# Router logits from uncentred rows, with the normalisation's weight and mean taken into the router's weights

## The chip, the cores and the metric

The kernel runs on one core of a Trainium2 chip. The metric is the device time of one execution in microseconds, lower is better. TensorE multiplies, ScalarE (ACT) and VectorE (DVE) take results out of PSUM and do the elementwise work, GpSimd (POOL) does the inverse square roots and the indirect transfers, and SyncE (SP) issues the weight loads. Each engine works through its own list in order and meets the others at semaphores.

## What is computed

The model has two layers over 512 rows of 1024 columns. Layer 0 mixes by gated linear attention, layer 1 by forgetting attention; after each mixer comes a layer norm, then a mixture of 16 experts with a router that both layers share, then a second layer norm. What bears on the change:

```
h = layer_norm(ALPHA * h + mix, ln_g[layer, 0], ln_b[layer, 0])
...
scores = softmax(xt @ router_w)          # xt: the rows of h, router_w: (1024, 16)
sel = scores + router_bias               # best group of four, then two experts in it
...
h = layer_norm(ALPHA * h + ffn, ln_g[layer, 1], ln_b[layer, 1])
```

With r the row before its norm, m its mean and s its inverse deviation, the logits are s * ((r - m) * g) @ W + b @ W. The same number is s * (r @ (g * W) - m * (sum over columns of g * W)) + b @ W.

## The kernel before, in words

The rows are held as four tiles (t = 0 to 3) of 128 rows, and the 1024 columns as eight blocks (k) of 128. A projection is a list of units: one unit is one 512-column block of the output for one tile, 24 products of 512 columns each, since every product is made of three (high times high, high times low, low times high) in `products` (L717 to L719). `unit` (L724) can do all eight k or a part of them. Weights come in pieces of 2 MB; SyncE issues piece n in `straight` (L463), which for n of 3 and more first waits until TensorE has freed an older piece. TensorE tells this by `marker` (L756, a tiny product at L758) at the end of the last unit of a piece. Piece 5 waits for the third marker, which comes at the end of unit 11; unit 12 (`U_GLA_TAIL - 4`) is the next on TensorE.

Before the mixer of layer 0 is done, a small constant is made once: b @ W for both layers. SyncE loads `shift_w` and two `shift_col` behind piece 3 (L475, L477), VectorE multiplies and reduces them (L2088, L2091), and TensorE sums over the partitions ahead of unit 14 (L1114), after waiting for VectorE.

In the output projection (units `U_GLA_TAIL + 8` on in layer 0, `U_OUT` on in layer 1) a tile has two units, p = 0 and 1. VectorE's `rows_normed` (L1642) adds the residual to each unit's result (L1649), takes statistics (L1652), and after the second unit of a tile aggregates them (L1678), centres the rows and multiplies them by the norm's weight (L1661), and then scales and shifts them (`scale`, L1694) into `Hp`, from which GpSimd stores them to DRAM (L593) for the experts' gathers. GpSimd makes the inverse deviation (L580).

The logits are made on TensorE from the centred rows: `turn_centred` (L806) transposes a tile in eight transposes (L814), ScalarE's `take_normed` copies them to `turned` (L1294), and `logits` (L818) multiplies them by the router's weights in sixteen short products (L822). For tiles 0 to 2 this lies between the units; the logits of tile 2 stand behind the last unit, and those of tile 3 in `entry_end` (L799), with products that compute nothing (`idle_products`, L797) between. The router's selection is a chain of small VectorE steps (`router`, L1723): scale the logits (L1734), add the constant (L1736), maximum, subtract (L1738), then ScalarE's exponential (L1329), then the choice (L1741 on). TensorE ranks the rows (L833, L836) and the first expert's rows are gathered (L607). SyncE loads the second gate matrix when the last rows' store has landed (L497).

Of the kernel before, what the change touches and what calls it, by code (L numbers as in the profile page):

```python
# [10 lines left out]
ALU = mybir.AluOpType  # L11
# [32 lines left out]
def yoco_trunk(nc, x, gla_w_in, gla_w_gk, gla_b_gk, gla_norm_g, gla_w_out, kv_w, forget_bias, fox_w_qg,  # L44
# [88 lines left out]
    with ctx:  # L133
# [28 lines left out]
        rw = sb("rw", [P, K, E])  # L162
# [24 lines left out]
        shift_logits = sb("shift_logits", [P, DEPTH, E])  # L187
# [27 lines left out]
        shift_sum = at(10240 + 5 * K * E + K * DEPTH * E, DEPTH, E)  # L215
# [42 lines left out]
        def onehot_of(e):  # L258
# [37 lines left out]
        rows_centred, centred_turned, centred_taken = (  # L296
            sem("rows_centred"), sem("centred_turned"), sem("centred_taken"))
# [71 lines left out]
        for p, t in OUT_ORDER:  # L369
            plan("ob", fox0 + 8 + p, (p, t), "dve")  # L370

# [80 lines left out]
        def _(sp):  # L452
# [10 lines left out]
            def straight(n0, srcs):  # L463
                for m, src in enumerate(srcs):
# [9 lines left out]
                    if n == 3:  # L474
                        sp.dma_start(shift_w, router_w.rearrange("(q k) n -> q k n", q=P)).then_inc(shift_loaded, 16)  # L475
                        for L in range(DEPTH):
                            sp.dma_start(shift_col[:, L, :], ln_b[L, 0:1, :].rearrange("a (q k) -> q (a k)", q=P)  # L477
                                         ).then_inc(shift_loaded, 16)
# [223 lines left out]
        def _(pe):  # L702
# [68 lines left out]
            def tail(L):  # L771
# [13 lines left out]
                for t in range(T):  # L785
                    pe.wait_ge(tp_dve, 2 * (4 * TP_MIX[L] + t + 1))
                    unit(u0 + 8 + 2 * t)
                    if t >= 1:
                        turn_centred(L, t - 1)
                    unit(u0 + 9 + 2 * t, frees=2 if t == T - 1 else 0)  # L790
                    if t >= 1:
                        logits(L, t - 1)
                entry_end(L)

# [11 lines left out]
            def turn_centred(L, t):  # L806
                pe.wait_ge(rows_centred, T * L + t + 1)
                if L == 0 and t == 0:
                    pe.wait_ge(tp_dve, 2 * T * (TP_MIX[0] + 1))
                for kk in range(2):  # L810
                    if L or t:
                        pe.wait_ge(centred_taken, 2 * (T * L + t) - 1 + kk)
                    for j in range(4):
                        mm = pe.transpose(ps[:, kk, j * P:(j + 1) * P],  # L814
                                          H[:, t, (4 * kk + j) * P:(4 * kk + j + 1) * P], ident[:, :])
                    mm.then_inc(centred_turned, 1)

            def logits(L, t):  # L818
                for k in range(K):
                    if k % 4 == 0:  # L820
                        pe.wait_ge(centred_taken, 2 * (T * L + t) + k // 4 + 1)
                    mm = pe.matmul(ps[:, 6, t * E:(t + 1) * E], turned[:, k, t * P:(t + 1) * P],  # L822
                                   rw[:, k, :], start=k == 0, stop=k == K - 1)
                if t == T - 1:
# [284 lines left out]
            for u in range(2 * H_A, U_GLA_TAIL):  # L1109
                if u == U_GLA_TAIL - 2:  # L1110
# [3 lines left out]
                    pe.matmul(ps[:, 6, 0:DEPTH * E], one[:, :].to_broadcast([P, P]),  # L1114
# [94 lines left out]
            for m in range(8):  # L1209
                unit(U_OUT + m, frees=2 if m == 7 else 0)  # L1210
                if m in (3, 4, 6):
                    turn_centred(1, (3, 4, 6).index(m))
                if m in (5, 6, 7):
                    logits(1, m - 5)
# [6 lines left out]
        def _(act):  # L1221
# [9 lines left out]
            def load_parameters():  # L1231
                act.dma_start(normg, gla_norm_g.to_broadcast([P, DV])).then_inc(par_loaded, 16)
                act.dma_start(rw[:, :, :], router_w.rearrange("(k p) n -> p k n", p=P)).then_inc(par_loaded, 16)
# [56 lines left out]
            def take_normed(L):  # L1290
                for t in range(T):
                    for kk in range(2):
                        act.wait_ge(centred_turned, 2 * (T * L + t) + kk + 1)
                        act.copy(turned[:, 4 * kk:4 * kk + 4, t * P:(t + 1) * P],  # L1294
                                 ps[:, kk, :].rearrange("p (k n) -> p k n", k=4)).then_inc(centred_taken, 1)
                    if t < T - 1:
                        scale_residual(L, t)
# [290 lines left out]
        def _(dve):  # L1588
# [53 lines left out]
            def rows_normed(L, order):  # L1642
# [3 lines left out]
                for u, p, t in order:  # L1646
# [21 lines left out]
                dve.wait_ge(rows_centred, T * L + T)  # L1668
                scale(N, T - 1)
# [53 lines left out]
            def router(L):  # L1723
# [537 lines left out]
```

## Time and profile before

| | |
|---|---|
| median of 3 runs | 1231.17 us (1229.59 to 1233.8) |
| profiled execution | 1230.52 us |
| span of its trace | 1228.8 us |
| granted TensorE clock, mean | 0.992 |
| TensorE busy | 1193.8 us (97%) |
| VectorE busy | 893.2 us (73%) |
| ScalarE busy | 703.7 us (57%) |

The span is what the engines' records cover; the execution's own time is 1.7 us longer. Starts of instructions are given in microseconds from the span's start. A row of the timeline names engine, line, operation and tiles; the bracket behind it is the idle time of the engine before it and what ended it. Durations of matmuls overlap, since they are pipelined: the distance from one start to the next tells what one costs in a stream.

### The profile page before, as it was taken

Reading aid. Unit: us, or ns where it says so; the run is one execution under the profiler, and the core shown is the slowest. Engines: PE = TensorE matmul, PEld = TensorE weight load, DVE = VectorE, ACT = ScalarE, POOL = GpSimd, SP = SyncE. Lnnn points to the kernel's source line nnn. Section 1 sums busy time; section 2 is a strip of 40 time slices with the busy share of each in tenths; the row PEclk is TensorE's granted clock in tenths of the full one; section 3 lists DMA queues with packets and bytes.
Section 4 is the critical chain, followed back from the end, with each engine's and each line's share of the span. In section 5 each row is a group of like instructions: output and inputs, shape, how many; then the busy total and the mean of one; then the engine's idle time right before and its main releaser. Section 6 shows DMA issues by size and latency. Waiting matters only on the chain.

```text
span 1228.8 us, 14990 instructions
## 1 busy us (share of the span) xinstructions
PE 1193.8 (97%) x5802; PEld 945.0 (77%) x5803; DVE 893.2 (73%) x1159; ACT 703.7 (57%) x866; POOL 183.9 (15%) x158
## 2 busy tenths in 40 slices
PE   7999999999999999999999999999999999999995
PEld 5787588877888888876887766768878888888873
DVE  5275555678999998989433555675679999998886
ACT  4432523357687786774333554573267778777672
POOL 1000100211132221210000000000212222122111
PEclk9999999999999999999899999999999999999998
DMA  8223021179999999987111420322289999999973
GB/s 286 71 85 122 1 103 70 52 257 411 358 368 378 368 370 377 358 340 281 69 70 52 154 86 18 103 84 88 78 314 381 373 362 376 379 367 371 370 276 137
DMA packets 66346, 281.52 MB, mean 229 GB/s; under 512 B 12854, under 2 KB 13110, under 8 KB 41698
## 3 DMA queue, kind: packets, MB, share of 16 engines
q1 hardware_dynamic: 49248, 247.55, 53.2%
q0 software_dynamic: 12288, 28.42, 8.1%
q10 hardware_dynamic: 4738, 4.57, 1.1%
q8 instruction: 47, 0.77, 0.3%
q14 instruction: 25, 0.20, 0.0%
HBM read 270.99 MB, written 25.20 MB: 241 GB/s over the span
## 4 chain that ended last, share of the span: by engine, by line
PE 83%; DMA 7%; DVE 6%; issue 2%; ACT 1%; POOL 0%; DVEq 0%; SPq 0%; ACTq 0%; POOLq 0%
PE ps L717 22%; PE ps L719 22%; PE ps L718 22%; DMA ring<-in_moe_w_up_dram 4%; PE ps L885 2%; PE ps L1168 2%; PE ps L1178 2%; DVE ring_r L1613 2%; PE ps L1191 2%; DMA ring<-in_moe_w_down_dram 1%; PE ps L894 1%; DMA ring<-in_kv_w_dram 1%; PE ps L822 1%; PE ps L1099 1%; PE ps L1087 1%
## 5 line engine op out<-in xcount | busy, mean ns | idle before, releaser
L1613 DVE TENSOR_TENSOR ring_r<-ring,ring_r 128x2048 fp32r<-128x2048 f32 x128 | 291.7, 2284 | 7.8 <-ACT ring_r L1346 7.8
L1346 ACT CAST ring_r<-ring 128x2048 fp32r<-128x2048 f32 x128 | 242.6, 1927 | 15.7 <-DMA ring<-in_moe_w_gate_dram 9.8
L718 PE MATMUL ps<-ring_r,xgT_r 128*128 128x512 f32 x528 | 205.9, 390 | 0.0
L1346 ACT CAST high_r<-ring 128x2048 fp32r<-128x2048 f32 x64 | 122.2, 1913 | 113.4 <-DMA ring<-in_moe_w_up_dram 113.4
L1613 DVE TENSOR_TENSOR ring_r<-ring,high_r 128x2048 fp32r<-128x2048 f32 x64 | 146.1, 2289 | 36.3 <-ACT high_r L1346 35.9
L613 POOL DMA_INDIRECT sum_rows<-arena,tokv x28 | 57.7, 2062 | 389.6 <-ACT arena L1399 389.6
L718 PEld LDWEIGHTS ps<-ring_r,xgT_r 128*128 128x128 f32 x528 | 99.3, 188 | 18.8
L717 PE MATMUL ps<-ring_r,xgT_r 128*128 128x512 f32 x272 | 109.1, 401 | 0.2 <-DVE ring_r L1613 0.2
L719 PE MATMUL ps<-ring_r,xgT_r 128*128 128x512 f32 x272 | 106.1, 390 | 0.0
L717 PE MATMUL ps<-high_r,xgT_r 128*128 128x512 f32 x256 | 102.9, 402 | 1.2 <-DVE xgT_r L1827 1.1
L717 PE MATMUL ps<-featT,ring_r 128*128 128x512 f32 x256 | 103.8, 405 | 0.0
L717 PE MATMUL ps<-ring_r,featT 128*128 128x512 f32 x256 | 102.4, 400 | 0.0
L1607 DVE TENSOR_TENSOR ring_r<-ring,ring_r 128x1024 fp32r<-128x1024 f32 x72 | 84.4, 1221 | 23.3 <-ACT ring_r L1259 23.3
L718 PE MATMUL ps<-ring_r,featT 128*128 128x512 f32 x256 | 100.3, 392 | 0.0
L719 PE MATMUL ps<-ring_r 128*128 128x512 f32 x256 | 100.3, 392 | 0.0
L719 PE MATMUL ps<-high_r,xgT_r 128*128 128x512 f32 x256 | 100.1, 391 | 0.0
L719 PE MATMUL ps<-featT,ring_r 128*128 128x512 f32 x256 | 100.1, 391 | 0.0
L718 PE MATMUL ps<-ring_r 128*128 128x512 f32 x256 | 99.8, 390 | 0.0
L717 PE MATMUL ps<-ring_r,hidT_r 128*128 128x512 f32 x240 | 93.8, 391 | 1.0 <-DVE ring_r L1613 1.0
L719 PE MATMUL ps<-ring_r,hidT_r 128*128 128x512 f32 x240 | 93.5, 390 | 0.0
L718 PE MATMUL ps<-ring_r,hidT_r 128*128 128x512 f32 x240 | 93.4, 389 | 0.0
L607 POOL DMA_INDIRECT arena<-h_rows,tokv x32 | 70.6, 2205 | 69.9 <-DVE tokg L1821 37.9
(288 smaller groups left out, 2118.8 us busy)
## 6 DMA issues: line engine op xcount, KB each, us to landing
ring<-in_moe_w_gate_dram SPq DMA_DIRECT2D x64, 1024.0 KB, 12.2
ring<-in_moe_w_up_dram SPq DMA_DIRECT2D x64, 1024.0 KB, 13.0
ring<-in_moe_w_down_dram SPq DMA_DIRECT2D x64, 1024.0 KB, 12.4
ring<-in_gla_w_in_dram SPq DMA_DIRECT2D x6, 2048.0 KB, 9.8
ring<-in_kv_w_dram SPq DMA_DIRECT2D x4, 2048.0 KB, 12.8
ring<-in_fox_w_qg_dram SPq DMA_DIRECT2D x4, 2048.0 KB, 8.1
ring<-in_gla_w_out_dram SPq DMA_DIRECT2D x2, 2048.0 KB, 7.8
h_rows<-arena POOLq DMA_DIRECT2D x8, 512.0 KB, 2.9
```

The lines of the kernel that those rows point to most:

```text
L607: pool.indirect_dma_start(out=dst, out_offset=None, in_=h_rows, in_offset=bass.IndirectOffsetOnAxis(ap=rows, axis=0), bounds_check=last_ro ...
L613: pool.indirect_dma_start(out=sum_rows, out_offset=bass.IndirectOffsetOnAxis(ap=rows, axis=0), in_=src, in_offset=None, bounds_check=last_ ...
L717: pe.matmul(o, left[0], right[0], start=k == 0, stop=False)
L718: pe.matmul(o, left[0], right[1], start=False, stop=False)
L719: return pe.matmul(o, left[1], right[0], start=False, stop=k == n_k - 1)
L885: mm = pe.transpose(ps[:, kk, j * P:(j + 1) * P], src[:, (4 * kk + j) * P:(4 * kk + j + 1) * P], ident[:, :])
L1168: pe.matmul(ps[:, SCORE + a, 0:(i + 1) * P], kq[rows, p % 3, 1, i * P:(i + 1) * P], kq[rows, p % 3, 0, 0:(i + 1) * P], start=True, stop=Tr ...
L1178: mm = pe.transpose(ps[:, TURNED + a, n * P:(n + 1) * P], prob[:, s % 3, a, n * P:(n + 1) * P], ident[:, :])
L1191: mm = pe.matmul(ps[a * DH:(a + 1) * DH, VALUE, n * P:S], v_b[:, n, c:c + DH], prob_t[:, a, n, n * P:S], start=n == 0, stop=n == T - 1, sk ...
L1346: act.copy(high, w).then_inc(half_high, 1)
L1607: dve.tensor_tensor(low, w, high.bitcast(F32), ALU.subtract).then_inc(w_low, 1)
L1613: dve.tensor_tensor(low, w, high.bitcast(F32), ALU.subtract).then_inc(half_low, 1)
```

## The change

The transposes take the rows as they stand after the residual's addition, one half (512 columns) at a time: the half of unit m is transposed in the middle of unit m + 1, and its products with the router's weights follow that unit. The router's weights are multiplied by the norm's weight for each layer beforehand, and the mean's part is subtracted from the logits. For this the norm's weights (`gain_rows`) are loaded by SyncE behind piece 5, transposed on TensorE ahead of unit 12, and used by VectorE. Centring now waits until both halves of a tile have been transposed. The scaling of the last tile is cut into two halves: the first ahead of the router's first step, the second behind the step that starts the exponential.

```diff
                     if n == 3:
                         sp.dma_start(shift_w, ...).then_inc(shift_loaded, 16)
...
+                    if n == 5:
+                        for L in range(DEPTH):
+                            sp.dma_start(gain_rows[L * K:(L + 1) * K, :], ln_g[L, 0:1, :].rearrange("a (k p) -> (a k) p", p=P)
                                          ).then_inc(shift_loaded, 16)
...
+        LOGITS_AFTER = ({m: (m - 1,) for m in range(1, 2 * T)}, {1: (0,), 3: (2, 1), 4: (3,), 5: (4,), 6: (5,), 7: (6,)})
...
+            def out_unit(L, u0, m):
+                unit(u0 + m, ks=range(K // 2))
+                if m:
+                    turn_rows_half(L, u0, m - 1)
+                unit(u0 + m, frees=2 if m == 2 * T - 1 else 0, ks=range(K // 2, K))
+                for n in LOGITS_AFTER[L].get(m, ()):
+                    logits_half(L, u0, n)
...
             def entry_end(L):
                 pe.wait_ge(half_high, half_count(L, 0))
                 idle_products(4, 7)
-                turn_centred(L, T - 1)
+                turn_rows_half(L, OUT_UNITS[L], 2 * T - 1)
                 idle_products(2, 7)
-                logits(L, T - 1)
+                logits_half(L, OUT_UNITS[L], 2 * T - 1)
...
+            def turn_rows_half(L, u0, m):
+                kk, t = units[u0 + m][2]
+                pe.wait_ge(*taken(u0 + m))
...
+                for j in range(4):
+                    mm = pe.transpose(ps[:, m % 2, j * P:(j + 1) * P],
+                                      H[:, t, (4 * kk + j) * P:(4 * kk + j + 1) * P], ident[:, :])
+                mm.then_inc(rows_turned, 1)
+
+            def logits_half(L, u0, m):
+                kk, t = units[u0 + m][2]
+                pe.wait_ge(rows_taken, 2 * T * L + m + 1)
+                for k in range(4 * kk, 4 * kk + 4):
...
             for u in range(2 * H_A, U_GLA_TAIL):
+                if u == U_GLA_TAIL - 4:
+                    pe.wait_ge(shift_loaded, 16 * (2 * DEPTH + 1))
+                    pe.wait_ge(z_min, T)
+                    pe.wait_ge(z_abs, T)
+                    pe.transpose(ps[:, 6, P:P + DEPTH * K], gain_rows, ident[0:DEPTH * K, 0:DEPTH * K]
+                                 ).then_inc(shift_done, 1)
                 if u == U_GLA_TAIL - 2:
                     pe.wait_ge(shift_in, 1)
...
                         dve.wait_ge(lnp_loaded, 32 * (N + 1))
+                        dve.wait_ge(rows_turned, turned_halves(L, t))
                         dve.scalar_tensor_tensor(out=H[:, t, :], in0=H[:, t, :], scalar=ln_mv[:, t, 0:1],
...
-                dve.wait_ge(rows_centred, T * L + T)
-                scale(N, T - 1)
...
                 logits = rt[11]
+                do(dve.tensor_tensor(rt[9], over_e(ln_mv[:, :, 0]), each_t(shift_logits[:, DEPTH + L, :], E), ALU.mult))
+                dve.wait_ge(rows_centred, T * L + T)
+                scale_last(2 * L, 0)
                 dve.wait_ge(rt_logits, L + 1)
                 dve.wait_ge(ln_rstd, 2 * L * T + T)
-                do(dve.tensor_tensor(logits, ps[:, 6, 0:T * E].rearrange("p (t e) -> p t e", t=T),
-                                     over_e(ln_r[:, :, 1]), ALU.mult))
+                do(dve.tensor_tensor(logits, ps[:, 6, 0:T * E].rearrange("p (t e) -> p t e", t=T), rt[9], ALU.subtract))
+                do(dve.tensor_tensor(logits, logits, over_e(ln_r[:, :, 1]), ALU.mult))
                 do(dve.tensor_tensor(logits, logits, each_t(shift_logits[:, L, :], E), ALU.add))
                 do(dve.tensor_reduce(rv[0], logits, AX.X, ALU.max))
                 dve.tensor_tensor(rt[0], logits, over_e(rv[0]), ALU.subtract).then_inc(rt_in, 1)
+                scale_last(2 * L, 1)
                 dve.wait_ge(rt_exp, L + 1)
...
-            dve.wait_ge(shift_loaded, 16 * (DEPTH + 1))
+            dve.wait_ge(shift_loaded, 16 * (2 * DEPTH + 1))
+            dve.wait_ge(par_loaded, 16 * 5)
+            dve.wait_ge(shift_done, 1)
+            gains = ps[:, 6, P:P + DEPTH * K].rearrange("p (a k) -> p a k", a=DEPTH)
             for L in range(DEPTH):
...
+                own.mark(dve.tensor_tensor(rw[:, L, :, :], rw_plain,
+                                           gains[:, L, :].unsqueeze(2).to_broadcast([P, K, E]), ALU.mult))
             own.settle(dve)
+            do(dve.tensor_reduce(shift_sum[:, DEPTH:, :], rw[:, :, :, :].rearrange("p a k e -> p a e k"), AX.X, ALU.add))
```

`scale_last(N, part)` does what `scale` does for the last tile, for half of the columns of each block. In layer 0 ScalarE's `scale_residual` of tile t - 1 now follows the copy of tile t's first half; in layer 1 those of tiles 0 to 2 follow the copies of units 3, 4 and 6.

## Rows read from the trace of the kernel before

**Rows 1.** The page, part 1: busy time, share of the span and instructions by engine.
```profile
PE 1193.8 (97%) x5802; PEld 945.0 (77%) x5803; DVE 893.2 (73%) x1159; ACT 703.7 (57%) x866; POOL 183.9 (15%) x158
```
**Rows 2.** Stretches: length, busy PE, PEld, DVE, ACT, POOL, granted clock, DMA share, GB/s.
```profile
113.00:150.00 37.00, 36.21 (x190) 18.47 (x190) 18.98 (x37) 17.57 (x53) 0.00 (x0) 1.00 0.16 58
204.00:248.00 44.00, 44.00 (x224) 37.19 (x224) 25.48 (x29) 11.65 (x11) 8.19 (x8) 1.00 0.09 37
300.00:460.00 160.00, 160.00 (x778) 133.76 (x777) 148.14 (x127) 122.82 (x106) 41.18 (x18) 1.00 1.01 369
```
**Rows 3.** Timeline at unit 12: start, duration, engine, line, operation.
```profile
89.04 0.48 PE L717 MATMUL ps<-ring_r,featT 128*128 128x512 f32 x1
89.21 0.38 SPq L458 DMA_DIRECT2D ring<-in_gla_w_in_dram  x1
...
100.87 0.41 PE L1114 MATMUL ps<-arena,one 128*128 128x32 f32 x2 [0.68 <-DVE arena L2091]
```
**Rows 4.** Transfers by tensor: count, KB each, median us from issue to landing.
```profile
ring<-in_gla_w_in_dram SPq DMA_DIRECT2D x2, 2048.0 KB, 7.8
...
ring<-in_gla_w_in_dram SPq DMA_DIRECT2D x1, 2048.0 KB, 7.9
arena<-in_ln_b_dram SPq DMA_DIRECT2D x2, 4.0 KB, 7.0
...
arena<-in_x_dram POOLq DMA_DIRECT2D x1, 0.5 KB, 2.6
```
**Rows 5.** Timeline of SyncE's queue around piece 3.
```profile
42.74 0.37 SPq L458 DMA_DIRECT2D ring<-in_gla_w_in_dram  x1
43.77 1.07 SPq L477 DMA_DIRECT2D arena<-in_ln_b_dram  x2
```
**Rows 6.** Stretch in layer 1's entry, columns as in rows 2.
```profile
904.50:907.50 3.00, 3.00 (x11) 2.29 (x10) 2.38 (x4) 0.12 (x1) 0.00 (x0) 0.50 0.66 178
```
**Rows 7.** Timeline of TensorE around a tile's transposes and logits in layer 0.
```profile
214.03 0.39 PE L719 MATMUL ps<-ring_r 128*128 128x512 f32 x1
214.26 1.03 PE L814 MATMUL ps<-ident,resid 128*128 128x128 f32 x8
215.36 0.40 PE L718 MATMUL ps<-ring_r,featT 128*128 128x512 f32 x1
...
220.36 0.39 PE L719 MATMUL ps<-ring_r 128*128 128x512 f32 x1
220.59 1.85 PE L822 MATMUL ps<-rw,turned 128*128 128x16 f32 x16
222.61 0.40 PE L718 MATMUL ps<-ring_r,featT 128*128 128x512 f32 x1
```
**Rows 8.** Chain of waits in layer 0's entry: start, duration, work.
```profile
248.06 0.70 DVE resid L1649
...
249.91 1.20 DVE resid L1661
...
251.16 1.09 PE ps L814 x8
...
254.48 0.24 DVE arena L1734
...
255.51 0.27 ACT arena L1329
...
255.80 0.23 DVE arena L1741
```
**Rows 9.** Timeline in layer 0's entry, the other engines' part.
```profile
251.64 2.21 DVE L1694 SCALAR_TENSOR_TENSOR arena<-resid,ln_r,arena 128x1024 f32<-128x1024 f32 x1 [0.54 <-POOL ln_r L580]
251.85 1.08 ACT L1294 COPY turned<-ps 128x512 f32<-128x512 f32 x2 [6.55 <-PE ps L814]
257.17 0.80 SPq L506 DMA_DIRECT2D ring<-in_moe_w_gate_dram  x2
262.68 1.13 POOL L607 DMA_INDIRECT arena<-h_rows,tokv  x1 [7.43 <-DVE tokv L1721]
```

More of the change, by code:

```diff
@@ L370, in yoco_trunk, with turned_halves @@
             plan("ob", fox0 + 8 + p, (p, t), "dve")
+        OUT_UNITS = (U_GLA_TAIL + 8, U_OUT)
+        LOGITS_AFTER = ({m: (m - 1,) for m in range(1, 2 * T)}, {1: (0,), 3: (2, 1), 4: (3,), 5: (4,), 6: (5,), 7: (6,)})
+        def turned_halves(L, t, kk=None):
+            at_m = [m for m in range(2 * T) if units[OUT_UNITS[L] + m][2][1] == t and kk in (None, units[OUT_UNITS[L] + m][2][0])]
+            return 2 * T * L + at_m[-1] + 1
         def unit_of(kind, blk):
@@ L783, in tail @@
                         transpose_tile(TP_MIX[L], s - 1, src)
[L785 to L792, printed above, removed]
-                entry_end(L)
+                for m in range(2 * T):
+                    if m % 2 == 0:
+                        pe.wait_ge(tp_dve, 2 * (4 * TP_MIX[L] + m // 2 + 1))
+                    out_unit(L, u0 + 8, m)
+                entry_end(L)
+            def out_unit(L, u0, m):
[5 more added lines that the diff above has]
+                    logits_half(L, u0, n)
             def idle_products(n, bank):
@@ L801, in entry_end @@
                 idle_products(4, 7)
[L802 removed]
+                turn_rows_half(L, OUT_UNITS[L], 2 * T - 1)
                 idle_products(2, 7)
[L804 to L821 removed]
+                logits_half(L, OUT_UNITS[L], 2 * T - 1)
+            def turn_rows_half(L, u0, m):
+                kk, t = units[u0 + m][2]
+                pe.wait_ge(*taken(u0 + m))
+                if L == 0 and m == 0:
+                    pe.wait_ge(tp_dve, 2 * T * (TP_MIX[0] + 1))
+                if m >= 2:
+                    pe.wait_ge(rows_taken, 2 * T * L + m - 1)
+                for j in range(4):
[6 more added lines that the diff above has]
+                for k in range(4 * kk, 4 * kk + 4):
                     mm = pe.matmul(ps[:, 6, t * E:(t + 1) * E], turned[:, k, t * P:(t + 1) * P],
[L823 to L824 removed]
+                                   rw[:, L, k, :], start=k == 0, stop=k == K - 1, skip_group_check=True)
+                if m == 2 * T - 1:
                     mm.then_inc(rt_logits, 1)
@@ L1113, in _ @@
                     pe.wait_ge(z_abs, T)
[L1114 removed]
+                    pe.matmul(ps[:, 6, 0:2 * DEPTH * E], one[:, :].to_broadcast([P, P]),
                               shift_sum.rearrange("p a e -> p (a e)"), start=True, stop=True).then_inc(shift_done, 1)
@@ L1209, in _ @@
             for m in range(8):
[L1210 to L1214, printed above, removed]
+                out_unit(1, U_OUT, m)
             entry_end(1)
@@ L1290, in take_normed @@
             def take_normed(L):
[L1291 to L1297, printed above, removed]
+                for m in range(2 * T):
+                    kk, t = units[OUT_UNITS[L] + m][2]
+                    act.wait_ge(rows_turned, 2 * T * L + m + 1)
+                    act.copy(turned[:, 4 * kk:4 * kk + 4, t * P:(t + 1) * P],
+                             ps[:, m % 2, :].rearrange("p (k n) -> p k n", k=4)).then_inc(rows_taken, 1)
+                    if L == 0 and kk == 0 and t:
+                        scale_residual(L, t - 1)
+                    if L == 1 and m in (3, 4, 6):
+                        scale_residual(L, (3, 4, 6).index(m))
             def scale_residual(L, t):
@@ L1667, in rows_normed, with scale_last @@
                         done.append(t)
-                dve.wait_ge(rows_centred, T * L + T)
-                scale(N, T - 1)
+            def scale_last(N, part):
+                c, t = slice(part * P // 2, (part + 1) * P // 2), T - 1
+                dve.wait_ge(ln_rstd, N * T + T)
+                if part:
+                    own.settle(dve)
+                ins = dve.scalar_tensor_tensor(out=blocks(Hp[:, t, :], K)[:, :, c], in0=dealt(H[:, t, :], K)[:, :, c],
+                                               scalar=ln_r[:, t, 1:2], in1=dealt(ln_p[:, 1, :], K)[:, :, c],
+                                               op0=ALU.mult, op1=ALU.add)
+                if part == 0:
+                    own.mark(ins)
+                else:
+                    ins.then_inc(ln_ready, 1)
             def statistics(N, t):
```

21 lines of the change are left out of this document (12 added, 9 removed).

## The prediction

> **What bounds the kernel now.** I read the page's first part, then busy time by stretch, then the waits of TensorE, then the chain of waits and the timeline at the three places that the change touches. TensorE is busy for 97% of the span, the next engine for 73% [rows 1]. The stretches say where that share is a real bound [rows 2]: in the output projection of layer 0 (204 to 248 us) TensorE is busy 44.00 of 44.00 us, and among the experts (300 to 460 us) 160.00 of 160.00. Between unit 12 and there it idles 0.68 us ahead of unit 14 [rows 3] and 0.79 us in the 37 us of the mixer's state products [rows 2]. So an instruction that is added to TensorE's list in these stretches, or a wait put there, moves everything behind it. The one place per layer where TensorE isn't the bound is the router's entry, behind the last output unit: there the chain goes through VectorE and back [rows 8], 7.74 us from 248.06, where VectorE takes up the last unit's result, to 255.80, the first step after the exponential. It occurs twice, once in each layer, with the same pieces.
>
> **The wait at unit 12.** This is the part with the largest price. Before, TensorE went from the third marker straight on to unit 12, whose first product starts at 89.04, and SyncE, released by that same marker, issued piece 5 at 89.21 [rows 3]. After, TensorE waits ahead of unit 12 for two loads that SyncE issues only behind piece 5. So the wait is at least as long as two small transfers take, and as long as a 2 MB one if they queue behind it. The trace has this very case one step earlier: piece 3 was issued at 42.74 and the two small loads of the norm's shift from 43.77 [rows 5]. Piece 3 landed after 7.9 us, at 50.6; the small ones, 4 KB each, took 7.0 us, so the second, issued some 0.5 us after the first, landed at 51.2 or so [rows 4]. They came in just behind the large one. With piece 5 taking 7.8 us [rows 4] it lands at 97.0, and the norm's weights at 97.2 to 97.6. The wait then lasts 8.2 to 8.6 us, and the small transpose behind it, priced by the product that follows VectorE's sum (0.41 us at 100.87 [rows 3], partly under its neighbour), adds 0.3. Taken: 8.7. In return the 0.68 us that TensorE waited at 100.87 for VectorE's sum goes [rows 3]: VectorE's added steps there (two products like its two old ones, one more reduction, some 1.4 us) end near 102.3, and unit 14 now starts near 108.7. Net +8.0 (7.5 to 8.5). Little of it can be taken back: TensorE idles 0.79 us between 113 and 150 and nothing from 204 to 248 [rows 2], so there is no later wait of that size that would merely start to be filled.
>
> Behind such a stop the clock may be lower. The trace shows one stretch at 0.50 of full speed (1.2 instead of 2.4 GHz), 904.5 to 907.5, behind short ranking and table products with gaps between them [rows 6]. Three microseconds at half speed cost a busy TensorE 1.5 us. No row shows a stop of 8 us in mid-kernel followed by dense products, so the price lies between 0 and 1.7; I take 1.3, since a complete stop is further from dense work than the stretch that lost the clock in rows 6. The Trainium skill ("TensorE: Matmul & The Clock Gate", Part 1) says that the slow clock is the default and that activity releases it, so that by its rule the restart is slow for certain and this term would be nearer 1.6; the trace agrees for layer 1 (0.50 at 904.5) and can't show it for unit 12. Sum of this part: +9.3 (7.5 to 10.2).
>
> **Work moved ahead of the last output unit, twice.** Before, three tiles were transposed and two multiplied with the router's weights among the units; the third tile's sixteen short products came behind the last unit, while VectorE was busy with the residual and the statistics and TensorE had nothing better to do. After, seven of the eight halves are transposed and six multiplied before that point. Prices from the stream [rows 7]: three 512-column products normally start 0.227 us apart (24 of them make a unit's 5.44 us). From 214.03 to 215.36 there are two such steps (0.45) and eight transposes, so these cost 0.88; from 220.36 to 222.61 two steps and sixteen short products, which cost 1.80. Before: 3 x 0.88 + 2 x 1.80 = 6.24. After, if halves cost half: 7 x 0.44 + 6 x 0.90 = 8.48; if each insertion pays a restart of some 0.08 (the first product behind it is that much slower): 9.0. So +2.2 to +2.8 per layer; taken +2.5. It can't be hidden, since TensorE is busy all of that stretch [rows 2]. Centring now waits until its tile's second half is transposed: 0.9 of short products, 2.7 of half a unit and 0.5 of transposes behind the unit's end, 4.2 in all, where it used to start 1.85 behind it [rows 8]. That holds VectorE 2.3 us per tile, with the scaling and the next residual queued behind it; VectorE is busy 25.48 of those 44 us, so this is under the next unit (6.8 us with its insertions), and ScalarE's copies and residual scalings likewise.
>
> **Behind the last unit, twice.** Counted from 248.06 [rows 8]. TensorE: eight short products of unit 6 (0.9), four idle products (0.9), then the last four transposes from +1.8; from the old start of transposes (251.16) to ScalarE's copy (251.85 [rows 9]) was 0.7, so they end at +2.5, where the old ones started at +3.1. The last logits are out at about +4.2, against +6.4. That would be a gain of 2.2, but VectorE isn't there: centring now waits for the transposes and starts at +2.5 instead of +1.85, ends at +3.7; the mean's product takes 0.25; then half of the last scaling (2.21 us in whole [rows 9], so 1.1) ends at +5.1. Before, that scaling lay beside the transposes and logits and cost nothing. Then the router's four old steps (1.03, from 254.48 to the exponential at 255.51 [rows 8]) and the new subtraction (0.26, like the first of these), to +6.4; then the other half of the scaling, 1.1, of which the exponential's own 0.3 is hidden beside it; the step that stood at +7.74 starts at +7.5. So -0.2 per layer. If a half of the scaling cost only what a 512-column step costs (0.70 [rows 8]) it would be -1.0; +0.1 if each half pays a start of its own.
>
> Two things hang on it. The last rows' store now starts 1.7 us later, so the second gate matrix (SyncE, 257.17 [rows 9]) is issued near 258.9 and runs into the first gather (issued 262.68), at most some 0.5 us of overlap: 0 to +0.5, taken +0.2. And TensorE's idle products behind the logits now end 2 us sooner relative to the ranking, so it stands still longer there; if the clock falls as in rows 6, the cost is up to 1.5 per layer, taken +0.2. Sum per layer: 2.5 - 0.2 + 0.2 + 0.2 = +2.7; for both +5.4 (2 x 1.2 to 2 x 4.9 with all ends at once).
>
> **Sum.** 9.3 + 5.4 = +14.7 on the profiled execution's 1230.52 (span 1228.8 plus 1.7): 1245.2. That execution lies 0.65 below the median of the runs shown, inside their spread of 4.2.
>
> **Rivals.**
> 1. *The norm's weights pass the load.* If the two small transfers don't queue behind piece 5, they take what the lone 0.5 KB transfer took, 2.6 us [rows 4], and land near 92.7. The wait is 3.7, less 0.7, and no slow clock: +3.3. With +5.4: 1239.2. Against it: the small loads behind piece 3 took 7.0. The Trainium skill ("DMA: Bandwidth & Descriptors", Queues, rings and completion order) says that completion isn't in order per issuing engine and that a transfer may use fewer than all rings, which leaves room for it; no run here shows such a case.
> 2. *The clock is lost at every weak place*: behind unit 12 and in both entries, as once in rows 6. Each entry pays 1.5 instead of 0.2, unit 12 pays 1.7: 1245.2 + 2.6 + 0.4 = 1248.2. For it: the dip at 904.5 came with less idling than there will be. Against it: the same products in layer 0 ran at full clock.
> 3. *The experts absorb it: not slower.* If the stream of weights, not TensorE, set the pace among the experts, TensorE's lateness there would be taken up by waits that exist anyway, and the time would stay near 1230.5. It decides if TensorE waits for weights by at least 15 us over the two expert stages; 300 to 460 us shows no idle at all [rows 2], so against it stands nearly everything, except that the transfers are as busy as TensorE there (share 1.01).
> 4. *The change doesn't do what it says*: the logits no longer wait for the normalisation, but the router still does, since VectorE centres and half scales ahead of the logits' first step. This is inside my sum; were the scaling to move out of the way, 2 us per layer less: 1241.
>
> **Chances.** Forecast 0.72 (own range 1241 to 1249), rival 1: 0.09, rival 2: 0.10, rival 3: 0.04, rival 4's lower time 0.05. The 8-in-10 range, 1238 to 1250, reaches to rivals 1, 2 and 4. A change of 0.3% (3.7 us) is about what can be told from none. Faster by more has no case of its own, 0.02 for what I overlook; within 0.3% is rival 3 and half as much again, 0.05; slower 0.93.
>
> **What would show it.** Right: one idle time of TensorE of about 8.5 us right behind the third marker, ended by a transfer into the arena; a lower granted clock in the next few microseconds; from the start of the first output unit to the end of the last 2.2 to 2.8 us more in each layer; a distance from the last unit to the first step after the exponential of 7.2 to 7.8; half scalings of about 1.1 us, one on each side of the exponential. Wrong: unit 12 starting before 95, an out stage no longer than before, or the experts' stage shorter by what was lost.

## The result, and the profile after

The change made the kernel slower: 1253.13 us (median of 4 runs, 1251.36 to 1256.45) against 1232.49 for the kernel before on the same chip (4 runs), a ratio of 1.0165 [1.012, 1.0209]. The forecast was 1245.2 with a range up to 1250.0: the direction was right, the size 8 us short. The profiled execution took 1251.36, span 1249.7, granted clock 0.982 (before 1230.52, 1228.8, 0.992).

The page's first part, and the three stretches that answer to [rows 2] (moved by 10, 12 and 16 us, about what the kernel is late there; columns as in rows 2):

```profile
PE 1203.7 (96%) x5803; PEld 954.7 (76%) x5804; DVE 895.6 (72%) x1168; ACT 703.8 (56%) x866; POOL 176.1 (14%) x158
```

```profile
123.00:160.00 37.00, 36.21 (x190) 18.48 (x189) 19.44 (x38) 18.04 (x53) 0.19 (x1) 1.00 0.17 58
216.00:260.00 44.00, 44.00 (x230) 37.04 (x229) 23.78 (x26) 10.28 (x10) 5.29 (x8) 1.00 0.09 36
316.00:476.00 160.00, 160.00 (x778) 133.91 (x777) 149.56 (x129) 121.43 (x105) 41.41 (x18) 1.00 0.98 368
```

TensorE is as full there as before, yet its busy time over the whole span grew by 10 us with one instruction more: products ran at half clock for longer, as the rows below show. At unit 12 the timeline of TensorE and SyncE shows the new wait, to be held against [rows 3]:

```profile
88.65 0.28 PE L772 MATMUL ps<-ident 128*128 128x2 f32 x2
...
88.95 0.38 SPq L468 DMA_DIRECT2D ring<-in_gla_w_in_dram  x1
89.38 0.85 SPq L491 DMA_DIRECT2D arena<-in_ln_g_dram  x2
...
97.10 0.28 PE L1132 MATMUL ps<-ident,arena 16*128 16x16 f32 x1 [8.18 <-DMA arena<-in_ln_g_dram]
97.31 0.80 PE L731 MATMUL ps<-ring_r,featT 128*128 128x512 f32 x1
...
102.12 0.39 PE L733 MATMUL ps<-ring_r 128*128 128x512 f32 x1
```

The marker at 88.65 was 88.90 before. The wait of 8.18 us is ended by the norm's weights, 7.7 us after the first of their two loads was issued. From 97.31 to 102.12 there are eleven product steps, 0.44 us each instead of 0.227: the clock fell during the stop and stayed down (columns as in rows 2):

```profile
91.00:94.00 3.00, 0.00 (x0) 0.00 (x0) 2.94 (x4) 3.00 (x4) 0.00 (x0) 0.63 1.02 390
...
97.00:100.00 3.00, 2.90 (x7) 2.33 (x8) 2.96 (x7) 0.00 (x0) 0.00 (x0) 0.50 0.00 0
100.00:102.00 2.00, 2.00 (x6) 1.57 (x5) 1.52 (x4) 0.00 (x0) 0.00 (x0) 0.50 0.00 0
102.00:105.00 3.00, 3.00 (x14) 2.49 (x14) 0.00 (x0) 0.00 (x0) 0.00 (x0) 0.99 0.00 0
```

In the output units the halves look like this on TensorE, answering to [rows 7] (L832 transposes a half, L840 multiplies one):

```profile
222.26 0.39 PE L733 MATMUL ps<-ring_r 128*128 128x512 f32 x1
222.49 0.60 PE L832 MATMUL ps<-ident,resid 128*128 128x128 f32 x4
222.85 0.48 PE L731 MATMUL ps<-ring_r,featT 128*128 128x512 f32 x1
...
225.46 0.39 PE L733 MATMUL ps<-ring_r 128*128 128x512 f32 x1
225.69 0.96 PE L840 MATMUL ps<-rw,turned 128*128 128x16 f32 x8
226.49 0.49 PE L731 MATMUL ps<-ring_r,featT 128*128 128x512 f32 x1
```

Behind the last unit VectorE's timeline of layer 0 answers to [rows 8, 9]; the step that stood 7.74 us behind the last take-up (L1741) is L1780 here:

```profile
260.28 0.69 DVE L1671 SCALAR_TENSOR_TENSOR resid<-resid,ps 128x512 f32<-128x512 f32 x1 [4.78 <-PE ps L733]
...
262.84 1.28 DVE L1684 SCALAR_TENSOR_TENSOR resid<-resid,ln_mv,arena 128x1024 f32<-128x1024 f32 x1 [0.71 <-PE ps L832]
...
264.29 1.28 DVE L1698 SCALAR_TENSOR_TENSOR arena<-resid,ln_r,arena 128x512 f32<-128x512 f32 x1
...
266.65 1.19 DVE L1698 SCALAR_TENSOR_TENSOR arena<-resid,ln_r,arena 128x512 f32<-128x512 f32 x1
267.77 0.20 DVE L1780 TENSOR_REDUCE arena<-arena 128x4 f32<-128x64 f32 x1
```

It comes 7.49 us behind the take-up. What follows on TensorE, with the transfers that matter (POOL's store of the last rows and first gather, SyncE's gate loads), is where the large loss lies:

```profile
264.31 4.81 PE L815 MATMUL ps<-high_r 128*128 128x512 f32 x20
...
268.14 0.58 POOL L607 DMA_DIRECT2D h_rows<-arena  x1 [5.36 <-DVE arena L1698]
...
271.16 0.18 PE L851 MATMUL ps<-picked_b,upto_b 128*128 128x16 bf16 x1 [2.05 <-DVE picked_b L1809]
...
271.18 0.80 SPq L520 DMA_DIRECT2D ring<-in_moe_w_gate_dram  x2
...
275.04 1.13 POOL L621 DMA_INDIRECT arena<-h_rows,tokv  x1 [5.80 <-DVE tokv L1756]
...
282.83 1.91 PE L903 MATMUL ps<-ident,arena 128*128 128x128 f32 x8
...
286.24 0.49 PE L731 MATMUL ps<-high_r,xgT_r 128*128 128x512 f32 x1
```

```profile
271.00:274.00 3.00, 2.84 (x24) 2.36 (x25) 2.08 (x8) 2.64 (x5) 0.00 (x0) 0.79 0.63 161
...
277.00:280.00 3.00, 3.00 (x14) 2.81 (x13) 0.16 (x1) 0.00 (x0) 0.56 (x1) 0.50 0.74 271
...
286.00:289.00 3.00, 3.00 (x14) 2.43 (x13) 3.00 (x3) 2.98 (x2) 0.51 (x1) 0.94 1.00 400
```

The idle products end at 269.1, TensorE stands still 2.05 us, and 1.5 us behind the ranking the clock goes to 0.50, from 272.7 to 286.4. The first expert's product starts 15.08 us behind the ranking; before, 10.62. The transposes at 282.83 waited for nothing: at half clock TensorE's own list had become longer than the gather. The same three places in the kernel before, with no stop ahead of the ranking:

```profile
259.21 0.18 PE L833 MATMUL ps<-picked_b,upto_b 128*128 128x16 bf16 x1
...
267.18 1.09 PE L885 MATMUL ps<-ident,arena 128*128 128x128 f32 x8 [0.80 <-DMA arena<-h_rows,tokv]
...
269.83 0.50 PE L717 MATMUL ps<-high_r,xgT_r 128*128 128x512 f32 x1 [0.63 <-DVE xgT_r L1827]
```

In layer 1, with the same stop of 2.07 us, the clock held past the ranking, and there the gather is late:

```profile
918.01 0.80 SPq L520 DMA_DIRECT2D ring<-in_moe_w_gate_dram  x2
...
921.47 1.11 POOL L621 DMA_INDIRECT arena<-h_rows,tokv  x1 [5.88 <-DVE tokv L1756]
...
927.66 1.64 PE L903 MATMUL ps<-ident,arena 128*128 128x128 f32 x8 [2.44 <-DMA arena<-h_rows,tokv]
```

The gather took 6.19 us here; in layer 0 before, 4.50 (issued 262.68, TensorE's wait ended 267.18). The clock fell only behind the wait for it, for 3.4 us, as long as the dip that the kernel before has in this entry [rows 6]:

```profile
928.00:932.00 4.00, 4.00 (x15) 3.22 (x14) 2.74 (x3) 3.25 (x4) 0.99 (x1) 0.57 0.87 280
```

All shifts of the profiled executions, stage by stage, by the same instruction in both traces:

| stage | predicted | measured |
|---|---|---|
| to the first state product (114.39, now 123.92) | +9.3 | +9.53 |
| to the last unit's take-up, layer 0 (248.06, now 260.28) | +2.5 | +2.69 |
| take-up to the ranking, layer 0 (11.15, now 10.88) | -0.2 | -0.27 |
| ranking to first expert product, layer 0 (10.62, now 15.08) | +0.4 | +4.46 |
| experts of layer 0 | 0 | -1.46 |
| mixer of layer 1 | 0 | +2.05 |
| output units, layer 1 (52.76, now 55.62) | +2.5 | +2.86 |
| take-up to the ranking, layer 1 (11.16, now 10.91) | -0.2 | -0.25 |
| ranking to first expert product, layer 1 (11.07, now 12.77) | +0.4 | +1.70 |
| rest | 0 | -0.4 |
| sum | +14.7 | +20.9 |

### The profile page after: what moved, and what is told of

The parts are those of the page before. It is cut to its first block, busy times and chain, and to the rows that moved or that the text cites. A ratio compares the mean times of both kernels' runs of the same rounds, so it can differ in the third digit from the quotient of the medians.

```text
span 1249.7 us, 15020 instructions
## 1 busy us (share of the span) xinstructions
PE 1203.7 (96%) x5803; PEld 954.7 (76%) x5804; DVE 895.6 (72%) x1168; ACT 703.8 (56%) x866; POOL 176.1 (14%) x158
## 4 chain that ended last, share of the span: by engine, by line
PE 83%; DMA 8%; DVE 5%; issue 2%; ACT 1%; POOL 0%; DVEq 0%; SPq 0%
PE ps L731 22%; PE ps L733 22%; PE ps L732 22%; DMA ring<-in_moe_w_up_dram 4%; PE ps L903 2%; PE ps L1192 2%; PE ps L1202 2%; DVE ring_r L1635 1%; PE ps L1215 1%; DMA ring<-in_moe_w_down_dram 1%; PE ps L815 1%; PE ps L912 1%; PE ps L840 1%; DMA ring<-in_kv_w_dram 1%; PE ps L780 1%
## 5 line engine op out<-in xcount | busy, mean ns | idle before, releaser
L731 PE MATMUL ps<-ring_r,featT 128*128 128x512 f32 x256 | 104.4, 408 | 0.0
L732 PE MATMUL ps<-ring_r,featT 128*128 128x512 f32 x256 | 101.4, 396 | 0.0
## 6 DMA issues: line engine op xcount, KB each, us to landing
ring<-in_moe_w_gate_dram SPq DMA_DIRECT2D x64, 1024.0 KB, 10.2
```

The costliest lines, as they stand in the source:

```text
L731: pe.matmul(o, left[0], right[0], start=k == 0, stop=False)
L732: pe.matmul(o, left[0], right[1], start=False, stop=False)
```

## The experiments

Distances "from E" count from the last unit's take-up by VectorE (248.06 before). Each kernel was timed beside the kernel before, whose medians in the three groups were 1232.35, 1231.85 and 1231.92.

**The wait at unit 12.** *stall_alone* is the kernel before with the old small loads moved behind piece 5 and a wait for them ahead of unit 12; nothing else of the change.

```diff
-                    if n == 3:
+                    if n == 5:
...
+                if u == U_GLA_TAIL - 4:
+                    pe.wait_ge(shift_loaded, 16 * (DEPTH + 1))
```

> The kernel before with one part of the change alone: the three small loads of the norm's shift stand behind piece 5 instead of piece 3, and TensorE waits for them ahead of unit 12; everything else as before. Theory A (the wait at unit 12 is one price by itself: 8.2 us of standing still, then about 5 us at half clock, less the 0.7 us that the later wait gives back): +9 to +10 us on the kernel before, TensorE idle 8.0 to 8.5 us ahead of unit 12 and at 0.50 of full clock until about 102. Rival (the stop is made up for later, or its clock is the doing of something else in the change): under +5 us.

Measured 1240.72, ratio 1.0061 [1.0036, 1.0086]: 7.5 us by the ratio and 8.4 by the medians, a little under the 9 to 10 expected. *gain_ahead* is the kernel after with the two loads issued ahead of piece 5; *gain_early* issues them with piece 3.

```diff
-                    if n == 5:
+                    if n == 3:
                         for L in range(DEPTH):
                             sp.dma_start(gain_rows[L * K:(L + 1) * K, :], ...
```

> The changed kernel with the two loads of the norm's weight issued ahead of piece 5 instead of behind it, still after the third marker. Theory A (they are late because they queue behind 2 MB): they land some 2.5 us after their issue, TensorE waits 2.5 to 3.5 us ahead of unit 12 instead of 8.2, and the clock stays at full speed: 6 to 8 us less than the changed kernel, +13 to +14.5 on the kernel before. Rival (a small load by these rows takes its 7 us anyway): wait of 7 us or more, time as the changed kernel, +20.

> The changed kernel with the two loads of the norm's weight issued behind piece 3, with those of the shift. Theory A: no wait ahead of unit 12; TensorE waits for VectorE's longer sum ahead of unit 14 instead (2 us where it was 0.7): +11 to +12.5 us on the kernel before, of which the output units are 2 x 2.7 and the entry of the experts 4.4 and 1.7. Rival (the price sits in the entries' lower clock, which varies): the time hardly moves, +15 or more.

gain_ahead 1244.11, 1.0098 [1.0073, 1.0123]; gain_early 1243.31, 1.0084 [1.0052, 1.0117]. In gain_early TensorE doesn't wait at unit 12; ahead of unit 14 it waits for VectorE 1.43 us instead of 0.68. The rows of stall_alone and of gain_ahead at unit 12:

```profile
97.61 0.80 PE L717 MATMUL ps<-ring_r,featT 128*128 128x512 f32 x1 [8.08 <-DMA arena<-in_ln_b_dram]
```

```profile
88.91 0.67 SPq L485 DMA_DIRECT2D arena<-in_ln_g_dram  x2
89.63 0.40 SPq L468 DMA_DIRECT2D ring<-in_gla_w_in_dram  x1
...
90.64 0.23 PE L1132 MATMUL ps<-ident,arena 16*128 16x16 f32 x1 [1.76 <-DMA arena<-in_ln_g_dram]
```

The same small loads make a wait of 8 us behind the 2 MB piece and of 1.8 ahead of it; with 1.76 the clock stayed at 1.00 there. gain_ahead gained a little more than expected (9.0 us off the 1253.13), gain_early 9.8. This part of the change thus costs 7.5 to 8.4 us by itself and 9 to 10 where it is taken out of the change, its clock included; the other 11 stand without it. The next kernels start from gain_early.

**The clock in the entry.** *more_idle* is gain_early with 30 idle products behind the logits instead of 20, *less_idle* the kernel before with 13.

```diff
-                idle_products(20, 4)
+                idle_products(30, 4)      # more_idle, on gain_early
+                idle_products(13, 4)      # less_idle, on the kernel before
```

> As gain_early, with 30 instead of 20 products that compute nothing behind the logits, so that TensorE doesn't stand still for 2 us ahead of the ranking. Theory B (this stand-still costs the clock in layer 0's entry, 13 us at 0.50, worth 3.2 us): full clock between the logits and the first expert of layer 0, 2.5 to 3.5 us less than gain_early. Rival (the clock falls there by when the chip looks, or for the products with 2 columns behind): a stretch at 0.50 in at least one entry as before, and less than 1.5 us of difference to gain_early.

> The kernel before with 13 idle products instead of 20 behind the logits, nothing else. TensorE then stands still some 2.1 us ahead of the ranking products instead of 0.5, as in the kernel after, while no transfer, no scaling and no product of the entry is moved. Theory (that standstill is what loses the clock in the entry, for 10 us and more): half clock from the ranking to the first expert products in layer 0, first expert product 2 to 4.5 us later per layer, the time 4 to 8 us above the kernel before. Rival (the clock in the entry of the kernel after falls for another reason, such as the short products moved out of it): full clock as before, time within 1 us.

more_idle 1240.54, 1.0072 [1.0047, 1.0097]: 2.8 us under gain_early, its first expert product 22.61 us from E in layer 0 instead of 25.33, at full clock all the way; in layer 1 the stop is gone too, and the clock fell later, with the wait for the gather, for 6.8 us from 914. less_idle, TensorE and then a stretch:

```profile
253.93 3.22 PE L797 MATMUL ps<-high_r 128*128 128x512 f32 x13
258.86 0.18 PE L833 MATMUL ps<-picked_b,upto_b 128*128 128x16 bf16 x1 [1.71 <-DVE picked_b L1770]
...
273.28 0.49 PE L717 MATMUL ps<-high_r,xgT_r 128*128 128x512 f32 x1 [0.63 <-DVE xgT_r L1827]
```

```profile
261.00:264.00 3.00, 3.00 (x12) 2.61 (x12) 1.64 (x8) 2.40 (x2) 1.13 (x1) 0.50 0.81 336
```

With nothing of the change in it, a standstill of 1.71 us ahead of the ranking was followed by 10 us at 0.50 (260.9 to 271.1), and the first expert product came 3.81 us later (25.58 from E against 21.77). Over all 11 runs the mean granted clock is 0.988, against 0.990 over the 21 runs of the kernel before beside it. So the standstill alone can cost the clock, but it doesn't each time: in layer 1 a stop of 1.68 did not. Its expected price on the whole kernel (4 to 8 us) isn't there: 1232.63, ratio 1.0005 [0.999, 1.0021]. Layer 0's loss came back: at layer 1's E the kernel was 1.57 us late, at the end 0.1. Some of what gave it back are waits of TensorE for VectorE that the kernel before has late among its experts, 0.98 and 0.30 us at 484 and 503, 0.37 and 0.58 at 1123 and 1142, and that less_idle doesn't have:

```profile
484.15 0.66 PE L894 MATMUL ps<-ident,arena 128*128 128x128 f32 x4 [0.98 <-DVE arena L1856]
...
1123.37 0.66 PE L894 MATMUL ps<-ident,arena 128*128 128x128 f32 x4 [0.37 <-DVE arena L1856]
```

**The gather behind the gate loads.** *gather_first* lets SyncE's gate loads wait for the first gather; *store_early* scales the last tile whole ahead of the router's first step, so that the store goes sooner (both on gain_early). *gate_late* is the kernel before with the gate loads held until the router has picked.

```diff
                         if n == 4:
-                            sp.wait_ge(last_rows_stored, 32 * (L + 1))
-                        if n == 6:
                             sp.wait_ge(gathered[0], ...)        # gather_first
...
                 scale_last(2 * L, 0)
+                scale_last(2 * L, 1)                            # store_early; the later call goes
...
                             sp.wait_ge(last_rows_stored, 32 * (L + 1))
+                            sp.wait_ge(rt_picked, L + 1)        # gate_late
```

> The kernel after with the two ln_g loads at piece 3 (so no wait at unit 12), and with SyncE's loads 4 and on of each expert stage waiting for the first gather to have landed instead of for the last rows' store. Theory (the gather's data move only after the gate loads that SyncE issued before it, so every delay of the store passes whole into the first expert product): from the gather's issue to the first rows on TensorE falls from some 6 us to 3 to 4 us in both layers, and the first expert product comes 1.5 to 3 us earlier per layer; the time falls by 2 to 5 us against the same kernel without this edit (1243.3), if the second gate matrix still arrives before its first product. Rival (the gather is slow by itself, the loads only happen to lie beside it): issue to landing stays within 0.5 us of before, and the time stays or rises by what the gate loads come later.

> The kernel after with the two ln_g loads at piece 3, and with both halves of the last scaling ahead of the router's first step. Theory (the store of the last rows opens the gate loads, and the gather's data move behind these): store and gate loads are issued 1.5 to 2 us earlier relative to the last unit's take-up, the gather's rows are turned 1 to 1.7 us earlier in spite of a router that begins up to 1 us later, and the time falls by 1 to 3 us against 1243.3. Rival (the router's list on VectorE sets the first expert product): the gather lands 0.5 to 1 us later than without the edit, and the time rises by 0.5 to 2 us.

> The kernel before with the second gate matrix's loads held until the router has picked (some 11.1 us behind the last unit's take-up, as in the kernel after, instead of 9.1). Theory (the gather's data lie behind these loads, so their delay goes through): the gather takes 5.3 to 6.2 us from issue to landing instead of 4.5, its rows are turned 0.8 to 1.7 us later per layer, and the time rises by 1.5 to 4 us. The prediction's term: 0 to 0.5 per layer, so under 1 us in all.

gather_first 1245.91, 1.0111 [1.0091, 1.0132]; store_early 1245.58, 1.0116 [1.0094, 1.0137]; gate_late 1234.62, 1.0016 [1.0002, 1.003]. The first two were to be faster than gain_early and came out 2.6 and 2.3 us slower. They could not price the gather: both lost the clock in both entries (0.50 for 10 to 14 us from the ranking on), so that TensorE's own list ended later than any gather. In gather_first the gate loads also went 8 to 9 us later, and TensorE's waits for VectorE's expert rows rose from 6.6 to 8.1 us; that the one made the other isn't shown. In store_early the rival's order held: the gate loads went 1 us sooner, but the router's list on VectorE ended later, so the gather was issued 0.7 and 1.2 us later than in gain_early. But gather_first shows the gather alone: issued 265.46, and SyncE, released by its landing, at 269.96, after 4.50 us. And gate_late has the clock and the late loads:

```profile
259.05 0.80 SPq L507 DMA_DIRECT2D ring<-in_moe_w_gate_dram  x2
...
268.23 1.37 PE L886 MATMUL ps<-ident,arena 128*128 128x128 f32 x8 [2.02 <-DMA arena<-h_rows,tokv]
```

Its gather, issued at 262.48 (14.64 from E), took 5.75 us instead of 4.50, and layer 0's first expert product came 1.49 later. (In its layer 1 the clock was at 0.50 from 890 to 900, ahead of the logits, and the ranking came 4.5 us late; so the time, 2.0 us up by the ratio where 1.5 to 4 was expected, is no evidence for the gather.) All entries in which TensorE or SyncE waited for the gather fit one picture:

| gate loads issued ahead of the gather by | gather took |
|---|---|
| none, or landed long ago (gather_first twice; all_mends twice; loads_ahead, layer 0) | 4.50, 4.55; 4.55, 4.30; 4.52 |
| 4.6 to 5.5 (before and logits_late, layer 0; stall_alone twice; gate_late, layer 1) | 4.50, 4.37; 4.52, 4.13; 4.37 |
| 3.4 to 3.5 (after, layer 1; more_idle twice; logits_late, layer 1; gate_late, layer 0) | 6.19; 5.53, 5.91; 5.51; 5.75 |

*loads_ahead* goes the other way, on the kernel logits_late below: the gate loads are released by the last centring, ahead of the store.

```diff
-                            sp.wait_ge(last_rows_stored, 32 * (L + 1))
+                            sp.wait_ge(rows_centred, T * (L + 1))
```

> The kernel with the two ln_g loads at piece 3 and the logits halves 5 and 6 behind the last unit, and in addition the second gate matrix's loads released by the last centring (some 4 us behind the last unit's take-up) instead of by the store of the last rows. Theory (the gather is late only by the overlap with these loads): issue to landing falls from 4.9 to 5.9 to 4.3 to 4.6 us in both layers though the store itself, now beside the loads, lands later; the time falls by 1 to 3 us from 1236.3, to 1233.5 to 1235.5. Rival (the store is pushed back past the router's end and the gather is issued later): the first expert product comes as late or later, the time 1236 to 1239.

1239.03, 1.0058 [1.004, 1.0077]: the rival's case. The gate loads went at 253.75, the store at 257.56, and the gather had to wait for the store:

```profile
266.20 1.13 POOL L621 DMA_INDIRECT arena<-h_rows,tokv  x1 [7.55 <-DMA h_rows<-arena]
```

The store, 2.9 us from issue to landing in the kernel before (the median of eight), took 7.8 beside the loads.

**The moved work.** *logits_late* (on gain_early) multiplies halves 4, 5 and 6 behind the last unit, 5 and 6 in the places of the six idle products there. *all_mends* joins logits_late, 30 idle products and gather_first's edit.

```diff
-        LOGITS_AFTER = ({m: (m - 1,) for m in range(1, 2 * T)}, {1: (0,), 3: (2, 1), 4: (3,), 5: (4,), 6: (5,), 7: (6,)})
+        LOGITS_AFTER = ({1: (0,), 2: (1,), 3: (2,), 4: (3,), 7: (4,)}, {1: (0,), 3: (2, 1), 4: (3,), 7: (4,)})
...
-                idle_products(4, 7)
+                logits_half(L, OUT_UNITS[L], 5)
                 turn_rows_half(L, OUT_UNITS[L], 2 * T - 1)
-                idle_products(2, 7)
+                logits_half(L, OUT_UNITS[L], 6)
```

> The kernel after with the two ln_g loads at piece 3, and with logits halves 5 and 6 multiplied in the places of the six idle products behind the last unit, half 4 behind the last unit's second part. Theory (TensorE is full during the output units, so what is moved out of them shortens them by its own duration): layer 1's output stage falls by 1.7 to 2.0 us and layer 0's by 1.7 to 2.0, while the step after the exponential stays within 0.3 us of 7.5 behind the last unit's take-up, so 3.4 to 4.0 us less in all than 1243.3. Rival (the idle products hold the clock, and the short products in their place lose it): the output stages shorten as said but the products behind them run at 0.50, and the time falls by under 2 us.

> The kernel after with four edits together: the two ln_g loads at piece 3, 30 idle products instead of 20 behind the logits, loads 4 and on behind the first gather, and logits halves 5 and 6 in the places of the six idle products. If the four terms (wait at unit 12, clock in the entry, gather behind the gate loads, work ahead of the last unit) are separate, this takes 9 to 10 + 2.8 + 2 to 5 + 3.4 to 4 off the 1253.1 of the change: 1231 to 1236, no faster than the kernel before by more than can be told. Rival (the terms share the same slack, or the clock falls elsewhere): 1237 to 1242.

logits_late 1236.34, 1.0037 [1.002, 1.0055], 7.0 us under gain_early, where 3.4 to 4.0 was expected. The output units shortened as expected, by 1.91 and 1.94 us, and the clock fell among the short products, as the rival had it. But the entries gained by it, 22.33 and 22.27 us from E to the first expert product instead of 25.33 and 26.18: the idle products themselves ran slowly and left a stop of 0.3 us at most. In layer 0 they reached past the router's choice, so that the ranking came 11.83 us from E instead of 10.92, and by then the clock was back:

```profile
254.71 7.36 PE L815 MATMUL ps<-high_r 128*128 128x512 f32 x20
261.92 0.18 PE L851 MATMUL ps<-picked_b,upto_b 128*128 128x16 bf16 x1
```

```profile
256.00:259.00 3.00, 3.00 (x8) 2.33 (x8) 2.79 (x11) 2.11 (x4) 1.10 (x2) 0.50 0.32 134
...
262.00:265.00 3.00, 3.00 (x31) 2.42 (x30) 2.27 (x5) 2.40 (x3) 0.00 (x0) 1.00 0.90 339
```

all_mends, 1244.86, 1.0103 [1.0081, 1.0124], missed both expectations. Layer 0's first expert product came at 21.51 from E, the earliest of all; then the gate weights, held behind the gather, were late (ScalarE, which takes them first, waited 4.80 us for them at 275.17, TensorE 2.45 for VectorE at 285.78), and in layer 1 thirty idle products at half clock ran past the router's choice, so that the ranking came 14.07 us from E. Repairs that help alone get in each other's way. No version beat the kernel before.

## Why the prediction was right in direction and wrong in size

**Right.** The small loads came in just behind the 2 MB piece: a wait of 8.18 us where 8.2 to 8.6 was said, and rival 1 is out. The first state product is 9.53 us late (9.3 said); within it the slow clock cost 2.3 (eleven steps of 0.44 instead of 0.227) rather than 1.3, and more than the 1.7 that was its upper bound. The Trainium skill's rule cited there, that the slow clock is the default ("TensorE: Matmul & The Clock Gate", Part 1), agrees with the 0.50 from 97 on; the prediction put the term at 1.6 by it. By either it was too low, and that the part as a whole came out within 0.3 us is luck: unit 12 started 8.27 us late, not 8.7, and later products gave back 1.0, not 0.7. Its list of TensorE's idle times ahead of 204 lacks one of 1.06 us at 196.89, which moved along whole. The output units grew by 2.69 and 2.86 (2.2 to 2.8 said, 2.5 taken): a half's transposes cost 0.36 and its short products 0.80 above the step of 0.227, and with the slower first product behind each, 0.45 and 0.90, as taken. Behind the last unit the chain came out as worked out: centring 2.56 us from the take-up (2.5 said), half scalings of 1.28 and 1.19 (1.1), the step behind the exponential at 7.49 (7.5).

**Wrong: the price of the standstill ahead of the ranking.** The prediction saw that the idle products would end 2 us sooner relative to the ranking, and priced it at up to 1.5 per layer, taken +0.2, the loss of the 3 us stretch of [rows 6]. The stop was 2.05 us, and the clock stayed at 0.50 for 13.6 us, until the first expert products: 4.46 us instead of 0.4 in layer 0. more_idle, with a late gather too but at full clock, needed 11.66 us from the ranking where the kernel after needed 15.08, so an estimated 3.4 of the 4.46 is the clock's alone; the rest would have been lost to the gather. less_idle shows the same with the stop alone (1.71 us, 3.81 later). The failed step is taking the length of one observed dip as the length of any dip: here the whole list up to the gathered rows ran slowly. Rival 2, the clock lost at every weak place, is what happened in layer 0, at more than twice its price.

**Wrong: the store's delay.** "0 to +0.5, taken +0.2" held that the gate loads, 1.7 us later, would overlap the first gather by half a microsecond. Issued 3.4 to 3.5 us ahead of it instead of 5.5, they stretch it by 1.0 to 1.7. In layer 1, where the clock held up to the gather, the gathered rows were turned 9.63 us behind the ranking instead of 7.86, and that is the whole loss there, 1.70. In layer 0 it was hidden under the slow list. The mistake is in the loads' end: they land 6.4 (layer 1) and 6.8 us (layer 0) after their issue, so they lie beside the gather for some 3 us, not half a one. The Trainium skill ("DMA: Bandwidth & Descriptors", Queues, rings and completion order) has each transfer engine change between queues after every packet, which by itself would let a small gather through between the loads. No run here shows that change of queues; the measured 5.5 to 6.2 against 4.1 to 4.6 says that about half of the overlap is waited out.

**Left out of the sum.** Rival 3, experts that absorb lateness, was put off with a stretch without idle time, 300 to 460 us. Waits that could absorb some lie outside it, for VectorE and not for weights. In the kernel after the one of 0.98 us at 484 is gone and that at 540 shorter, which took back 1.46 us in layer 0; in layer 1 some was taken back and some lost again, 0.4 in all; not 15. And layer 1's mixer lost 2.05, some 1.6 of it around its products of 32 columns and the first ones behind them, where the clock was at 0.50 for 10.2 us instead of 6.8:

```profile
622.00:630.00 8.00, 8.00 (x33) 7.52 (x33) 0.65 (x3) 1.56 (x3) 0.00 (x0) 0.50 0.33 122
```

That this belongs to the change isn't shown: 10.2 stood in gain_early, gain_ahead, gather_first, store_early, logits_late, all_mends (13.7 in stall_alone), 6.8 in more_idle, less_idle, gate_late and loads_ahead, and the two sets don't divide by any one edit. It stays open, as does why layer 1 of the kernel after kept its clock behind the same stop.

## What to carry to other kernels

A small load that a full engine waits for belongs ahead of the large one on its queue: the same two loads made a wait of 8.2 us behind it, of 1.8 ahead of it, and none at that place when issued two pieces earlier. When work is taken away in front of a serial chain, look at what TensorE does in the time that becomes free, and fill it to the end of the chain but not past it; the price of a stop is the whole list that runs slowly behind it. A saving of 0.25 us on a chain is not one if the last store behind it moves by 1.7 and a gather hangs on that store.

## What the runs showed beyond that

Over all traces there are 13 router entries in which TensorE stood still for 1.7 to 2.7 us ahead of the ranking; in 11 of them the clock fell to 0.50 within 3 us of it, for 10 to 14 us in ten and for 3.4 in one. In the 13 entries with a stop of at most 0.5 us it did so in none, though in five it had already fallen earlier, around the logits. Nor does a fall need a stop: in layer 1's mixer the clock falls in every kernel, in the one before at 607.4, among products of 32 columns that had followed each other without idle time since 602.15. So a stop of 1.7 to 2.7 us in these entries loses the clock mostly, not always, and a term for it is better given as a chance times the slow list's length than as a small sure cost. And an entry's microseconds are not the kernel's: of the 10.8 us that logits_late gained in its output units and entries, the time shows 7.0, and of less_idle's 3.8 next to nothing.
